# A hybrid encoder layer on eight cores: three sets of products, query weight blocks in other places and another order, two gather buffers exchanged

**Trace summary.** How to read it: one execution, slowest core, us unless ns; L and a number is a source line. 1 busy time by engine, 2 the same in 40 slices (tenths; PEclk the granted TensorE clock), 3 DMA queues, 4 the chain that set the end, 5 groups by cost and what they waited for, 6 DMA issues and landing times.

```text
span 979.4 us, 9994 instructions; the slowest of 8 cores (961.3 to 979.4 us)
## 1 busy us (share of the span) xinstructions
PE 576.7 (59%) x2922; PEld 450.6 (46%) x2922; DVE 647.1 (66%) x942; ACT 262.4 (27%) x495; POOL 231.3 (24%) x180
## 2 busy tenths in 40 slices
PE   7978879999999998999998772000000000000245
PEld 5767668888777776788873551000000000000121
DVE  5869855654545545748674536987798779877842
ACT  2757644433433435430010211210011001100011
POOL 2545540000000000028561022341113111415410
PEclk8999999999999999999999986555555555555577
DMA  7646358655445336659549979999999999999994
GB/s 208 171 133 176 132 162 231 195 153 162 139 130 162 115 110 176 173 174 323 187 141 322 335 255 335 335 339 349 344 341 346 342 333 337 351 341 343 337 338 167
DMA packets 40969, 238.55 MB, mean 244 GB/s; under 512 B 5449, under 2 KB 10889, under 8 KB 28628
## 3 DMA queue, kind: packets, MB, share of 16 engines
q0 software_dynamic: 9968, 134.22, 39.7%
q1 hardware_dynamic: 30948, 103.70, 35.0%
HBM read 227.95 MB, written 9.96 MB: 243 GB/s over the span
## 4 chain that ended last, share of the span: by engine, by line
DMA 34%; PE 11%; DVE 5%; issue 4%; POOL 1%; DVEq 0%; ACT 0%; SPq 0%; POOLq 0%; ACTq 0%
DMA expert_pair_work<-peer_uv,picks 12%; DMA expert_pair_w_out<-peer_uv,picks 7%; DMA expert_pair_x<-peer_uv,picks 5%; DMA expert_pair_v<-peer_uv,picks 5%; PE banks L781 5%; DMA w_out_rows_dft<-peer_wq 4%; PE banks L1371 3%; DVE expert_sums L2063 3%; PE banks L1569 1%; PE banks L2073 1%; POOL expert_pair_work L1966 0%; PE banks L1493 0%; POOL expert_pair_w_out L1966 0%; DVE expert_pair_w_out L2008 0%; PE banks L1743 0%
## 5 line engine op out<-in xcount | busy, mean ns | idle before, releaser
L272 PE MATMUL banks<-ones_sb 128*128 128x128 f32 x86 | 13.5, 308 | 292.5 <-DVE expert_sums L2063 292.5
L272 PEld LDWEIGHTS banks<-ones_sb 128*128 128x128 f32 x86 | 11.8, 214 | 298.6 <-issue 298.6
L324 PE MATMUL banks<-h0T_split,in_w_split 128*128 128x512 f32 (+1 forms) x320 | 121.6, 380 | 8.2 <-DVE in_w_split L147 7.6
L147 DVE TENSOR_TENSOR in_w_split<-raw_weights,in_w_split 128x1024 fp32r<-128x1024 f32 x86 | 101.8, 1221 | 34.8 <-ACT in_w_split L141 34.3
L326 PE MATMUL banks<-h0T_split,in_w_split 128*128 128x512 f32 (+1 forms) x320 | 120.9, 378 | 0.0
L325 PE MATMUL banks<-h0T_split,in_w_split 128*128 128x512 f32 (+1 forms) x320 | 120.7, 377 | 0.0
L141 ACT ACTIVATE in_w_split<-raw_weights 128x1024 fp32r<-128x1024 f32 x88 | 89.3, 1053 | 33.3 <-DMA raw_weights<-w_in 26.7
L1432 POOL TENSOR_TENSOR products<-products,imaginary_part 128x512 f32<-128x512 f32 x15 | 19.1, 1272 | 315.8 <-DVE products L1413 315.5
L2008 DVE SCALAR_TENSOR_TENSOR expert_pair_work<-expert_pair_work,h 128x2048 f32<-128x2048 f32 x27 | 61.8, 2290 | 39.7 <-DMA expert_pair_work<-peer_uv,picks 39.7
L2031 ACT ACTIVATE expert_weights<-expert_dots 128x1 f32<-128x1 f32 x60 | 12.1, 202 | 263.2 <-DVE expert_pair_work L2008 118.1
L1966 POOL DMA_INDIRECT expert_pair_work<-peer_uv,picks x27 | 38.6, 1428 | 146.0 <-DVE expert_sums L2063 125.5
(11 more groups left out here) (312 smaller groups left out, 1218.9 us busy)
## 6 DMA issues: line engine op xcount, KB each, us to landing
raw_weights<-w_in SPq DMA_DIRECT2D x88, 512.0 KB, 5.6
spectra<-spectrum_piece SPq DMA_DIRECT2D x16, 512.0 KB, 3.6
filter_spectrum<-spectra SPq DMA_DIRECT2D x16, 512.0 KB, 8.0
h<-x SPq DMA_DIRECT2D x4, 1024.0 KB, 14.8
w_out_rows<-w_out SPq DMA_DIRECT2D x4, 1024.0 KB, 13.7
wq_in_Y<-peer_wq SPq DMA_DIRECT2D x4, 1024.0 KB, 13.9
wq_in_w_out<-peer_wq SPq DMA_DIRECT2D x4, 1024.0 KB, 23.4
w_pairs<-f_w SPq DMA_DIRECT2D x8, 256.0 KB, 7.5
```

Source lines behind the costliest of these rows:

```text
L147: engine.tensor_tensor(self.part(i, 1), self.raw[:, i % RAW, :], self.part(i, 0).bitcast(F32), ALU.subtract).then_inc(self.lo_ready[i % 2], 1)
L272: pe.matmul(bank[:, 0:P], ones[:, :], ones[:, :], start=True, stop=True)
L324: pe.matmul(out, hi, xs[:, 0, k, 0:cols], start=k == 0, stop=False)
```

**Timings so far.**

- measured time, median of 3 runs: 974.36 us (970.44 to 1024.62)
- the profiled execution's own time: 980.99 us
- its span on the slowest core: 979.4 us
- spans of the eight cores: 961.3 to 979.4 us
- busy: TensorE, VectorE, GpSimd: 59%, 66%, 24%
- DMA moved: 238.55 MB, mean 244 GB/s
- of that by the gathers' queue: 134.22 MB

**Reference program.**

```python
D_MODEL = 2048; SEQ = 512; N_KEYS = 128; N_EXPERTS = 128 * 128
PEER_HEADS = 8; PEER_TOPK = 16

h = layer_norm(x, ln0_g, ln0_b)
...
hyo = hyena(hy, conv_w, conv_b, kf, hy_bias)      # two long convolutions by FFT, each gated
mix = group_rms_norm(jnp.concatenate([attn, hyo], -1), mix_norm_g[l]) @ w_out[l]
h = layer_norm(alpha * h + mix, ln1_g[l], ln1_b[l])
ffn = peer(h, peer_wq[l], peer_subkeys[l], peer_u[l], peer_v[l])
h = layer_norm(alpha * h + ffn, ln2_g[l], ln2_b[l])

def peer(h, wq, subkeys, U, V):
    q = (hf @ wq).reshape(T, PEER_HEADS, PEER_QDIM)
    q1, q2 = q[..., :128], q[..., 128:]
    s1 = einsum('thd,kd->thk', q1, subkeys[0]); s2 = einsum('thd,kd->thk', q2, subkeys[1])
    v1, i1 = top_k(s1, 16); v2, i2 = top_k(s2, 16)
    sc, ci = top_k(v1[..., :, None] + v2[..., None, :], 16)   # 16 of 256 candidates
    e = row of i1 * 128 + row of i2
    g = softmax(sc)
    ...
    a = einsum('tkd,td->tk', U[e], h)
    w = g * gelu(a)
    out = einsum('tk,tkd->td', w, V[e])                        # 128 experts per token
```

**Modification.** The convolutions keep three sets of `products` and `imaginary_part` instead of four; VectorE's piece m waits for GpSimd's combination m-3 instead of m-4. The space that becomes free takes one more query block (`wq_beside_products`), loaded after spectrum 10. The other blocks move: none lies in `w_out` rows 4, 5 and 7 any more, so the three blocks that waited for `out_ready` are loaded after the second own back transform and the output products 0 and 1. Block 14 takes the place of block 0 after chunk 0, and block 15 lies in `idft`. The load order behind block 3 is 5, 6, 7, 15, 12, 13, 14 where it was 12, 13, 14, 15, 5, 6, 7. The early buffers of gathers 2 and 3 are exchanged; gather 2's buffer now lies over no query block and waits for none of them, and gather 3's still lies over `wq[4]` and waits for chunk 1.

```diff
--- before.py
+++ after.py
@@ -1281,6 +1281,7 @@
                                                 ("piece", 9), ("back", 2), ("piece", 10), ("piece", 11), ("back", 3)]
     STEPS += [("piece", 12), ("piece", 13), ("own", 0), ("piece", 14), ("piece", 15)]
     SETS = 4
+    PRODUCTS = 3
 
     READS = [("piece", m) for m in range(5)] + [("back", 0), ("piece", 5), ("piece", 6), ("piece", 7), ("back", 1),
                                                 ("piece", 8), ("piece", 9), ("back", 2), ("piece", 10), ("piece", 11),
@@ -1290,8 +1291,8 @@
         self.dft, self.idft, self.G, self.Y, self.acc = dft, idft, G, Y, acc
         self.z_tok, self.x1_tok, self.dft_landed, self.g_landed = z_tok, x1_tok, dft_landed, g_landed
         self.even = work.sb("input_even", [P, 2, 2, UNIT])
-        self.prod = work.sb("products", [P, 4, 2, 2, UNIT])
-        self.im_part = work.sb("imaginary_part", [P, 4, 2, UNIT])
+        self.prod = work.sb("products", [P, self.PRODUCTS, 2, 2, UNIT])
+        self.im_part = work.sb("imaginary_part", [P, self.PRODUCTS, 2, UNIT])
         self.idft_landed = s.sem("idft_landed")
         self.u_ready = s.sem("input_pieces_ready")
         self.even_ready = s.sem("input_even_ready")
@@ -1396,19 +1397,19 @@
         self.real(dve, m)
 
     def imaginary(self, dve, m):
-        G, im_part = self.G[:, m % 4], self.im_part[:, m % 4]
+        G, im_part = self.G[:, m % 4], self.im_part[:, m % self.PRODUCTS]
         F = self.banks("piece", m).rearrange("p (s a) c -> p a s c", a=2)
         self.fold(dve, m)
         dve.wait_ge(self.folded, m + 1)
         dve.wait_ge(self.g_landed[m % 4], 16 * (m // 4 + 1))
-        if m >= 4:
-
-            dve.wait_ge(self.y_ready, m - 3)
+        if m >= self.PRODUCTS:
+
+            dve.wait_ge(self.y_ready, m + 1 - self.PRODUCTS)
         dve.tensor_tensor(im_part, F[:, 1, :, :], G[:, 0, :, :], ALU.mult)
         dve.tensor_tensor(F[:, 1, :, :], F[:, 1, :, :], G[:, 1, :, :], ALU.mult).then_inc(self.im_by_im, 1)
 
     def real(self, dve, m):
-        G, prod = self.G[:, m % 4], self.prod[:, m % 4]
+        G, prod = self.G[:, m % 4], self.prod[:, m % self.PRODUCTS]
         F = self.banks("piece", m).rearrange("p (s a) c -> p a s c", a=2)
         dve.tensor_tensor(prod, F[:, 0, :, :].unsqueeze(1).to_broadcast([P, 2, 2, UNIT]), G, ALU.mult
                           ).then_inc(self.multiplied, 1)
@@ -1426,10 +1427,10 @@
 
     def combine(self, engine, m):
         c, j = self.PIECES[m % self.NP]
-        prod = self.prod[:, m % 4]
+        prod = self.prod[:, m % self.PRODUCTS]
         engine.wait_ge(self.multiplied, m + 1)
         im = prod[:, 1, :, :]
-        engine.tensor_tensor(im, im, self.im_part[:, m % 4, :, :], ALU.add).then_inc(self.im_ready, 1)
+        engine.tensor_tensor(im, im, self.im_part[:, m % self.PRODUCTS, :, :], ALU.add).then_inc(self.im_ready, 1)
         engine.wait_ge(self.im_ready, m + 1)
         engine.wait_ge(self.re_ready, m + 1)
         if m >= self.NP and j == 0:
@@ -1952,7 +1953,7 @@
             pool.wait_ge(self.summed, before[-1] + 1)
         elif self.slot(n) >= len(self.early):
             pool.wait_ge(self.routing.used, 3 if self.slot(n) == len(self.early) else 4)
-        elif n >= 2:
+        elif n == 3:
             pool.wait_ge(self.routing.used, 2)
 
     def gather_pair(self, pool, a, n):
@@ -2157,17 +2158,19 @@
         hT = late.sb("h1_turned", [P, KC, OWN])
         late.at = at["work"] + 8 * KB
         h1 = late.sb("h1", [P, D])
-        late.at = at["work"] + 32 * KB
+        late.at = at["work"] + 24 * KB
+        beside = late.sb("wq_beside_products", [P, D])
         spare = late.sb("wq_in_work", [P, D])
         x1 = mid.sb("h1_centred", [P, D // 2])
         second = SecondNorm(s, mid, mixing, acc, x1, h1, hT, halves, consts)
         assert mid.at <= at["x1_end"] + 8 * KB
 
-        in_G, in_Y, in_w_out = (place(name).sb(f"wq_in_{name}", [P, n, WB])
-                                for name, n in (("G", 2), ("Y", 4), ("w_out", 4)))
-        wq = [in_Y[:, SecondNorm.ORDER.index(j), :] for j in range(4)]
-        wq += [spare[:, :], w_out[4], w_out[5], w_out[7]]
-        wq += [tile[:, i, :] for tile in (in_G, in_w_out) for i in range(tile.shape[1])]
+        in_G, in_Y, in_w_out, in_idft = (place(name).sb(f"wq_in_{name}", [P, n, WB])
+                                         for name, n in (("G", 2), ("Y", 4), ("w_out", 4), ("idft", 1)))
+        wq = [in_Y[:, 0, :], beside[:, :], in_Y[:, 1, :], in_Y[:, 2, :]]
+        wq += [spare[:, :], in_Y[:, 3, :], in_w_out[:, 0, :], in_w_out[:, 1, :]]
+        wq += [in_G[:, i, :] for i in range(2)]
+        wq += [in_w_out[:, 2, :], in_w_out[:, 3, :], in_Y[:, 0, :], in_idft[:, 0, :]]
         wq = [block.rearrange("p (x c) -> p x c", x=4) for block in wq]
 
         in_v = place("v").sb("wq_in_v", [P, 4, 2, 512])
@@ -2180,6 +2183,7 @@
         rows = place("work")
         rows.at = at["work"] + 16 * KB
         early += [rows.sb(f"expert_pair_work{i}", [P, 2, D])[:, :, :] for i in range(3)]
+        early[2:] = [early[3], early[2]]
         later = [place("v").sb("expert_pair_v", [P, 2, D])]
         ends = place("w_out")
         later += [ends.sb(f"expert_pair_w_out{i}", [P, 2, D]) for i in range(2)]
@@ -2208,8 +2212,8 @@
                 convs.load_spectrum(sp, a["spectra"], m)
                 if m < 10:
                     load_w_out(m - 4)
-                if m == 11:
-                    load_wq(4)
+                if m in (10, 11):
+                    load_wq(1 if m == 10 else 4)
 
             sp.wait_ge(convs.gated, 16)
             second.load_params(sp, a)
@@ -2229,15 +2233,21 @@
             load_wq(10, 11)
 
             sp.wait_ge(mixing.back_ready, 2)
-            load_wq(1, 3)
+            load_wq(3)
             routing.load(sp, a)
-
-            for k in range(4):
+            load_wq(5)
+
+            for k in range(2):
                 sp.wait_ge(mixing.product_done, k + 1)
-                load_wq(12 + k)
-
-            sp.wait_ge(mixing.out_ready, 2)
-            load_wq(5, 6, 7)
+                load_wq(6 + k)
+            load_wq(15)
+
+            for k in range(2, 4):
+                sp.wait_ge(mixing.product_done, k + 1)
+                load_wq(10 + k)
+
+            sp.wait_ge(routing.used, 1)
+            load_wq(14)
 
             sp.wait_ge(routing.used, Routing.NH)
             experts.load_params(sp, a)
```

**Effect.** The edit hardly moved the run time (-0.38%).

| | before | after |
|---|---|---|
| measured time, median of 19 runs each | 972.84 us | 967.02 us |
| compared runs alone, mean | 971.1 us (12 runs) | 967.6 us (17 runs) |
| ratio of the compared runs | | 0.9962, 95% interval 0.9943 to 0.998 |
| the profiled execution's own time | 980.99 us | 972.12 us |
| spans of the cores in it | 961.3 to 979.4 us | 956.4 to 970.6 us |

Some executions of either kernel ran in a slower state, in which the cores of one die or of both show a lower granted clock; the compared runs are those without it. The change takes 0.38% off by the ratio, about 3.7 us (3.6 us by the means). The forecast was 965.0 us in 958 to 972, from a sum of 9.5 us off. The time fell into the range, but only 3.7 of the 9.5 us came. Note that the profiled execution of before took 980.99 us, 9.9 us over the mean of the runs beside it; that of after took 972.12 us, 4.5 us over.

What follows compares the result with a forecast made beforehand. The prediction took the DMA engines, full from the first gathers at 341 GB/s, as the bound. Filling the hole (6 to 7 us) and moving one block (3.1 us) summed to about 9.5 us off: likeliest 965.0 us, in 958 to 972.

Steps and rivals of the forecast that it cites:

- The hole: DMA engines run dry at 572 to 580 us while gather 2 waits for query chunk 1; filling it gives 6 to 7 us.
- The moved block: One query block of 1.05 MB moves ahead of the saturated stretch, into the convolutions: 3.1 us at 341 GB/s.
- Three sets: In the convolutions, three sets should cost nothing: GpSimd waits 22.2 us for VectorE's products, and a three-piece lag is still long.
- The early issue of gather 2: Gather 2 waits for no block, follows gather 1 at about 562; with gather 3 it queues 4.2 MB, 12 us, over the hole.
- The strongest way to the other side: Gathers beside the last block loads make blocks 13, 14, chunk 3 and second picks late; early buffers stay full: about 982 us.

Runs made afterwards that it cites:

- the repeat: The changed kernel measured once more with no edit, in another series beside the kernel before: ratio 0.992 to before, mean of 5 compared runs 969.7 us.

**Why the prediction was right in its mechanism and wrong in its sum.**

**The main cause.** The kernel before had a hole in the DMA stream on some of its cores: gather 2 waited for query chunk 1, whose last block landed late, and the 16 DMA engines ran dry. In a profile of the kernel before with only the three sets of products changed (ratio 0.9993 to before), two cores lost 7 us in this way, two lost 3.2 us and four lost under 1 us. Their spans come in the same order: 975 to 979 us, 971 us, 963 to 965 us. The time is that of the slowest core, so closing the hole counts although half of the cores have none. It gave 3.4 us and the block moved out of the full stretch 4.1 us when the two were taken apart, in a series in which the whole change gave 7.5 us (977.2 to 969.7 us); on record the whole change gave 3.7 us. The forecast was too high because it charged every execution with the hole of the worst core of one long execution.

**What bounds the kernel** was read rightly. From the first gathers on the DMA engines are full (share 0.99 to 1.00 at 341 to 346 GB/s over 200 us), and the cores that lost DMA time are the long ones. The lost time isn't all of it: the slowest core of that second profile was 15.5 us longer than one without a hole and had lost only 6.5 us more. Its first gather also went out 3.1 us later, and its DMA engines had moved 1.4 MB less in the 60 us before (266 against 290 GB/s), 4.2 us at 341 GB/s by estimate.

**The hole: right in mechanism, mis-sized.** The prediction took 6 to 7 us for it, from one core. That was core 6 of an execution that took 980.99 us, where the measured runs of the same kernel had a median of 974.36 us; the other seven cores lost 0.5 to 1.3 us. The page before showed both: the profiled execution's time beside the median, and one core at 979.4 us over spans of 961.3 to 971.5 us. The term should have been less: what the kernel's time loses by the hole in a usual run. With the moved block (query block 1) back among the late loads of the changed kernel, so that the hole is closed and no block has left the full stretch, the kernel took 973.75 us against 977.15 us of before. The DMA engines then lost only 0.4 to 0.8 us in the stretch of the hole on every core. So the term measured 3.4 us in that series. The slowest core gained 3.4 us, the three fastest nothing (962.5, 963.8 and 965.0 us against 962.1, 963.8 and 964.6). That a core which had lost 7 us gives the kernel less, because the next cores stand at 971 to 973 us, is argued and not shown: only one execution of each kernel has a trace.

**The moved block: about as predicted, by a longer way.** 1.05 MB at 341 GB/s was 3.1 us in the sum. With that block put back alone the changed kernel went from 969.68 to 973.75 us, 4.1 us. On the fastest cores it is worth only 1.3 us (961.2 against 962.5). The prediction had not seen that with one block less the queue runs empty ahead of the first gather: the DMA engines lose 2.1 us in the mean in 552 to 600 us where they lost 0.5 us with the block late. By that balance the block would be worth 1.5 us; why the slowest core gains 4.1 stays open, so the agreement with 3.1 is in part luck.

**The sum.** 9.5 us were forecast, 3.7 us measured on record (ratio 0.9962, 0.9943 to 0.998; 971.1 to 967.6 us in the means), and 7.5 us in the repeat (977.2 to 969.7 us, ratio 0.992, 0.9902 to 0.9937). The two intervals don't meet, so the gain depends on the series in which it is measured. Before differs more (971.1 and 977.2 us) than the changed kernel (967.6 and 969.7 us), which fits a hole that was smaller or rarer in the runs on record. That is argued, not shown: of those runs only one of each kernel has a trace. If the moved block gave its 3.1 us there too, 0.6 us were left for the hole, against 6 to 7 us in the sum.

**Three sets cost nothing that can be measured**, as predicted: the kernel before with three sets alone has a ratio of 0.9993 (0.997 to 1.0015). GpSimd waits 22.1 us for VectorE's products in the changed kernel, and 22.2 us before.

**The early issue of gather 2** was given most of the credit, and the changed kernel doesn't need it. With the blocks of chunk 1 early and block 1 moved, gather 2 was made to wait for chunk 1 again. It went out 1.9 us behind gather 1, the hole did not come back (1.8 us of DMA time lost in the mean, against 2.1), and the compared runs had a median of 970.1 us against 969.4. The new places and order of the loads close the hole by themselves. Whether the free gather 2 would close it by itself isn't shown. With blocks 1, 5, 6 and 7 late and gather 2 free the kernel took 0.9948 of before (0.9928 to 0.9968), 4.0 us less, and the hole was gone; but block 14 was loaded behind the blocks of chunk 1 there and not ahead of them, so that chunk 1 had one block less to wait for.

**The strongest way to the other side** (the last blocks late, with them chunk 3 of the query product and the second round of picks, and the early buffers full; about 982 us) didn't come about: the changed kernel's chunk 3 ended at about 580 us on its slowest core, and VectorE began its second round of picks only at 610.3 us.

**Two traces side by side** would have said 8.8 us (979.4 to 970.6), close to the forecast, for reasons that aren't the change's. The gathers ran at 341 GB/s in one and 346 in the other; the same changed kernel ran at 341 to 343 elsewhere. From gather 6 to the last gather the eight cores took 329.2 to 333.2 us before and 324.2 to 329.0 after, about 4 us of the 8.8; the repeat of the changed kernel took 329.5 to 331.5 us for it. The rest holds the hole of the slowest core of an unusually long execution.

**What to carry to other kernels.**

Before a hole in the trace is priced, look at it on every core, and set the profiled execution's own time beside the median: a hole of one core in an execution 6.6 us over the median is not 6 us of the kernel. The time of a kernel on many cores moves with its slowest core, and a core that is healed can give back no more than its distance to the next one that isn't healed. When a transfer is moved out of a full stretch, look whether the queue ahead of that stretch now runs dry: here it did for 2.1 us in the mean. And before one cause is given the credit for a hole that is gone, list what else in the order of the loads has changed.

**What the runs showed of the hardware.**

The cores of a pair are not served alike. In the profile of the kernel before, a load of 1 MB issued at 505 to 512 us landed in 6.3 to 6.6 us on cores 0, 2, 4 and 6 and in 4.8 to 4.9 us on cores 1, 3, 5 and 7; in that of the kernel with three sets alone it took 6.1 to 7.0 us on cores 1, 3, 4 and 7 and 4.7 to 4.9 us on cores 0, 2, 5 and 6. Both times one core of each of the pairs 0 and 1, 2 and 3, 4 and 5, 6 and 7 is the slow one, and not always the same. These are the cores on which gather 2 was late, by 8.0 to 17.0 us, where it was 1.9 to 3.9 us on the others. Why a core is the slow one of its pair isn't shown.

The last block of chunk 1 was issued 17.8 us ahead of gather 0 on a core of the quick kind and landed in 22.0 us. On a core of the other kind it was issued 17.9 us ahead, took 37.1 us and landed 19.1 us after gather 0's issue, with gathers 0 and 1 moving beside it. The spans of the same kernel's cores lay 16 us apart in that execution. The Trainium skill, DMA: Bandwidth & Descriptors, section "Queues, rings and completion order", says that each DMA engine takes turns between the queues that have work for it, a packet at a time. The trace agrees as far as it goes: the blocks and the gathers were in different queues (q1 and q0 of the profile), and on that second core gather 0, issued 17.9 us behind the block, had landed by 569.1 us, 4.8 us ahead of it.

One execution can stream faster or slower than another by 1% with the same program: the changed kernel's gathers ran at 341 to 343 GB/s on all cores in one profile and at 344 to 346 in another. Whether that goes with the execution or with the chip isn't known. Over a stream of 330 us it is 3 to 4 us, as much as this change gave on record.
